# A blocked triangular inverse: the two lower levels in pairs of 64-row diagonal tiles, and the inverse stored folded

### Which function is being tuned?

```python
def step(state, inp):
    r_t, w_t, k_t, v_t, kk_t, a_t = inp
    sa = jnp.einsum('bhij,bhj->bhi', state, -kk_t)
    state = (state * w_t[:, :, None, :]
             + sa[..., :, None] * (kk_t * a_t)[:, :, None, :]
             + v_t[..., :, None] * k_t[:, :, None, :])
    return state, jnp.einsum('bhij,bhj->bhi', state, r_t)

_, o = lax.scan(step, state0, xs)        # over 4096 tokens
```

### What was edited?

At levels 0 and 1 nothing lies outside the two 64x64 diagonal blocks of X. So X is kept folded: for each of the 128 rows only the 64 columns of its own diagonal block (`X` is `[P, 2, CB, H, HC]`, and `folded(r)` gives the place of a 16x16 block). `below` and `joined` at these levels become two matmuls of 64 rows and 64 columns for each head, at the upper left and at the lower right of the array, with 32 moving columns each in place of one matmul of 128x128 with 64. The product T, the masks, the masked copy, the two transposes and the memset of X have half the columns. XT keeps its full width, since `last_corner` still writes its upper right quarter, but its lower left quarter is no longer written. `solve` therefore no longer uses XT as one 128x128 matrix: it is a matmul with the upper 64 rows (64x128) and one with the lower right tile (64x64) that adds to it, for each head.

```diff
-        X = sb("X", [P, 2, CB, H, C])
+        X = sb("X", [P, 2, CB, H, HC])
-        mN = sb("mN", [P, 2, HC], I32)
+        mN = sb("mN", [P, 2, HC // 2], I32)
...
+        def folded(r):
+            return slice(r.start % HC, r.start % HC + r.stop - r.start)
+
+        def left_half(t, l):
+            return t.rearrange("p h (b two x) -> p h b two x", two=2, x=DB << l)[:, :, :, 0, :]
+
+        def tile_rows(j):
+            return slice(j * HC, (j + 1) * HC)
+
+        def below_of(c, l):
+            return T[:, c, :, :] if l == NL - 1 else flat(T[:, c, :, :])[:, 0:H * HC // 2].rearrange("p (h t) -> p h t", h=H)
...
                 def t_out(b, l, c):
                     r = slice(HC, C) if l == NL - 1 else slice(0, P)
+                    w = HC if l == NL - 1 else HC // 2
                     past(act, t_mm, b, at(l, c))
-                    activate(flat(T[r, c, :, :]), bank[4 + c][r, 0:H * HC], ACT.Copy).then_inc(t_d.sem, 1)
+                    activate(flat(T[r, c, :, :])[:, 0:H * w], bank[4 + c][r, 0:H * w], ACT.Copy).then_inc(t_d.sem, 1)
...
 # below
                         if l < NL - 1:
-                            left = X[:, b % 2, c, h, :].rearrange("p (b two x) -> p b two x", two=2, x=DB << l)[:, :, 0, :]
-                            g = mm(bank[4 + c][:, h * HC:(h + 1) * HC], abr[:, b % 3, c, h, :], left, start=True, stop=True)
+                            left = left_half(X[:, b % 2, c, :, :], l)
+                            for j in range(2):
+                                r = tile_rows(j)
+                                g = mm(bank[4 + c][r, h * HC // 2:(h + 1) * HC // 2], abr[r, b % 3, c, h, r], left[r, h, :, :], start=True, stop=True)
...
 # joined
                         if l < NL - 1:
-                            g = mm(D[:, h * HC:(h + 1) * HC], XT[:, b % 2, c, h, :], T[:, c, h, :], start=True, stop=True)
+                            for j in range(2):
+                                r = tile_rows(j)
+                                g = mm(D[r, h * HC // 2:(h + 1) * HC // 2], XT[r, b % 2, c, h, 0:HC], below_of(c, l)[r, h, :], start=True, stop=True)
...
 # solve
+                    def upper(h):
+                        mm(bank_u[:, h * HD:(h + 1) * HD], XT[0:HC, n % 2, c, h, :], of(r1, h)[0:HC, :], start=(h == 0), stop=False, skip_group_check=True)
+
+                    upper(0)
                     for h in range(H):
-                        g = mm(bank_u[:, h * HD:(h + 1) * HD], XT[:, n % 2, c, h, :], of(r1, h), start=True, stop=True)
+                        if h + 1 < H:
+                            upper(h + 1)
+                        g = mm(bank_u[HC:C, h * HD:(h + 1) * HD], XT[HC:C, n % 2, c, h, 0:HC], of(r1, h)[HC:C, :], start=False, stop=True, skip_group_check=True)
...
 # start_inverse, widened
-                        nc.vector.transpose(XT[:, b % 2, c, :, :], X[:, b % 2, c, :, :]).then_inc(x_d.sem, 1)
+                        nc.vector.transpose(XT[:, b % 2, c, :, 0:HC], X[:, b % 2, c, :, :]).then_inc(x_d.sem, 1)
```

More of the change, by code:

```diff
@@ L1058, in inverted_in @@
                         r = slice(j * DB, (j + 1) * DB)
-                        sp.dma_start(X[r, b % 2, :, :, r].rearrange("p c h j -> p (c h) j"), m.DX[j].rearrange("g i j -> i g j"))\
+                        sp.dma_start(X[r, b % 2, :, :, folded(r)].rearrange("p c h j -> p (c h) j"), m.DX[j].rearrange("g i j -> i g j"))\
                             .then_inc(x_in.sem, 16)
@@ L1210, in _ @@
                     keep(f, 2 * nn - 1, [[2 * nn, nb], [0, 2 * nn]], -1)
-                    chain(nc.gpsimd.tensor_copy(mN[:, l, :].rearrange("p (b x) -> p b x", x=nn), f[:, :, 0:nn]))
+                    for j in range(2):
+                        r = tile_rows(j)
+                        chain(nc.gpsimd.tensor_copy(mN[r, l, :].rearrange("p (b x) -> p b x", x=nn), f[r, j * nb // 2:(j + 1) * nb // 2, 0:nn]))
                 pool.sem_inc(cst, 1)
@@ L1575, in below @@
                         if l < NL - 1:
-                            left = X[:, b % 2, c, h, :].rearrange("p (b two x) -> p b two x", two=2, x=DB << l)[:, :, 0, :]
-                            g = mm(bank[4 + c][:, h * HC:(h + 1) * HC], abr[:, b % 3, c, h, :], left, start=True, stop=True)
+                            left = left_half(X[:, b % 2, c, :, :], l)
+                            for j in range(2):
+                                r = tile_rows(j)
+                                g = mm(bank[4 + c][r, h * HC // 2:(h + 1) * HC // 2], abr[r, b % 3, c, h, r], left[r, h, :, :], start=True, stop=True)
                         else:
                             g = mm(bank[4 + c][HC:C, h * HC:(h + 1) * HC], abr[0:HC, b % 3, c, h, HC:C],
-                                   X[0:HC, b % 2, c, h, 0:HC], start=True, stop=True)
+                                   X[0:HC, b % 2, c, h, :], start=True, stop=True)
                     g.then_inc(t_mm.sem, 1)
@@ L1588, in joined @@
                         if l < NL - 1:
-                            g = mm(D[:, h * HC:(h + 1) * HC], XT[:, b % 2, c, h, :], T[:, c, h, :], start=True, stop=True)
+                            for j in range(2):
+                                r = tile_rows(j)
+                                g = mm(D[r, h * HC // 2:(h + 1) * HC // 2], XT[r, b % 2, c, h, 0:HC], below_of(c, l)[r, h, :], start=True, stop=True)
                         else:
-                            g = mm(D[0:HC, h * HC:(h + 1) * HC], T[HC:C, c, h, :], XT[HC:C, b % 2, c, h, HC:C], start=True, stop=True)
+                            g = mm(D[0:HC, h * HC:(h + 1) * HC], T[HC:C, c, h, :], XT[HC:C, b % 2, c, h, 0:HC], start=True, stop=True)
                     g.then_inc(d_mm.sem, 1)
@@ L1786, in start_inverse @@
                     for c in range(CB):
-                        nc.vector.transpose(XT[:, b % 2, c, :, :], X[:, b % 2, c, :, :]).then_inc(x_d.sem, 1)
+                        nc.vector.transpose(XT[:, b % 2, c, :, 0:HC], X[:, b % 2, c, :, :]).then_inc(x_d.sem, 1)
                 def halves(l):
-                    return mN[:, l, :].rearrange("p (b x) -> p b x", x=DB << l).unsqueeze(1).to_broadcast([P, H, P // (2 * DB << l), DB << l])
+                    return mN[:, l, :].rearrange("p (b x) -> p b x", x=DB << l).unsqueeze(1).to_broadcast([P, H, HC // (2 * DB << l), DB << l])
                 def widened(b, l, c):
                     past(dve, d_mm, b, at(l, c))
-                    D = bank[4 + c][:, H * HC:2 * H * HC]
-                    left = X[:, b % 2, c, :, :].rearrange("p h (b two x) -> p h b two x", two=2, x=DB << l)[:, :, :, 0, :]
+                    D = bank[4 + c][:, H * HC:H * HC + H * HC // 2]
+                    left = left_half(X[:, b % 2, c, :, :], l)
                     done(low_d, b, at(l, c), copy_if(left, halves(l), D.rearrange("p (h b x) -> p h b x", h=H, x=DB << l)))
                     if l == 0:
-                        g = nc.vector.transpose(XT[:, b % 2, c, :, :], X[:, b % 2, c, :, :])
+                        g = nc.vector.transpose(XT[:, b % 2, c, :, 0:HC], X[:, b % 2, c, :, :])
                     else:
@@ L1804, in widened @@
                             hi = slice(j * HC + 32, j * HC + 64)
-                            g = nc.vector.transpose(XT[lo, b % 2, c, :, hi], X[hi, b % 2, c, :, lo])
+                            g = nc.vector.transpose(XT[lo, b % 2, c, :, 32:HC], X[hi, b % 2, c, :, 0:32])
                     g.then_inc(x_d.sem, 1)
```

### What did one profiled run look like?

One profiled execution on the slowest core, in us unless ns is written; L12 is line 12 of the kernel. 1 busy time (PEld: TensorE's weight loads), 2 busy tenths in 40 slices (PEclk: granted clock), 3 DMA queues, 4 the chain that ended last, 5 costly groups with the idle time before them and its releaser, 6 DMA issues. The chain is left out here.

```text
span 1578.8 us, 29240 instructions; the slowest of 8 cores (1562.1 to 1578.8 us)
## 1 busy us (share of the span) xinstructions
PE 1396.2 (88%) x11499; PEld 1022.2 (65%) x11499; DVE 993.7 (63%) x1776; ACT 750.4 (48%) x1395; POOL 453.6 (29%) x599
## 2 busy tenths in 40 slices
PE   5786989899999999999983389999999993999987
PEld 5772555746474566646471278888888981788863
DVE  3697555445552556355524578889888843899872
ACT  1332323333333333333225657788788535577751
POOL 1012303212311303130103312132231201688952
PEclk9999999999999999999997568999999986899999
DMA  8951151224542162233143112222121104866201
GB/s 265 307 190 60 61 81 60 34 88 62 103 46 79 60 91 63 43 100 42 54 45 79 43 49 55 65 60 64 44 54 20 26 12 104 196 141 149 107 1 54
DMA packets 131285, 128.74 MB, mean 82 GB/s; under 512 B 82726, under 2 KB 109449, under 8 KB 126505
## 3 DMA queue, kind: packets, MB, share of 16 engines
q1 hardware_dynamic: 130925, 126.79, 33.2%
q0 software_dynamic: 224, 0.08, 0.2%
HBM read 90.83 MB, written 36.00 MB: 80 GB/s over the span
## 5 line engine op out<-in xcount | busy, mean ns | idle before, releaser
L500 PE MATMUL pmm<-hh,wh 128*128 128x512 f16 (+3 forms) x832 | 269.0, 335 | 14.5 <-DVE vst L691 9.1
L500 PE MATMUL pmm<-hl,wh 128*128 128x512 f16 (+3 forms) x832 | 268.8, 335 | 0.0
L500 PE MATMUL pmm<-hh,wl 128*128 128x512 f16 (+3 forms) x832 | 268.7, 335 | 0.0
L674 DVE RECIPROCAL stdb<-stdb 128x512 f32<-128x512 f32 (+1 forms) x48 | 122.4, 2550 | 135.4 <-ACT stdb L609 135.4
L770 POOL CAST stage<-qn 128x512 f16<-128x512 f32 (+1 forms) x48 | 24.1, 503 | 508.0 <-DVE qn L680 503.3
L2186 ACT ACTIVATE p<-psc,xb,sc 128x512 f32<-128x512 f32 x160 | 124.7, 781 | 60.5 <-PE psc L2268 59.7
L2161 POOL TENSOR_TENSOR plo<-p 128x512 f16<-128x512 f32 x120 | 139.4, 1187 | 19.7 <-ACT p L2186 19.5
L500 PEld LDWEIGHTS pmm<-hh,wh 128*128 128x128 f16 x832 | 83.0, 100 | 88.7 <-DVE vst L691 9.8
L500 PEld LDWEIGHTS pmm<-hl,wh 128*128 128x128 f16 x832 | 83.0, 100 | 76.0 <-issue 12.4
L500 PEld LDWEIGHTS pmm<-hh,wl 128*128 128x128 f16 x832 | 83.0, 100 | 68.9 <-issue 1.6
L2359 DVE TENSOR_REDUCE mx<-pm 128x1 f32<-128x512 f32 x160 | 104.4, 683 | 20.6 <-PE pm L2240 19.7
(11 more groups left out here) (380 smaller groups left out, 3533.4 us busy)
## 6 DMA issues: line engine op xcount, KB each, us to landing
xt<-in_x SPq DMA_DIRECT2D x32, 512.0 KB, 10.4
wst<-in_w_in SPq DMA_DIRECT2D x8, 1860.0 KB
adaw<-in_ada_w SPq DMA_DIRECT2D x8, 1536.0 KB
scratch_z<-stage SPq DMA_DIRECT2D x40, 256.0 KB, 2.1
scratch_v<-vst SPq DMA_DIRECT2D x32, 260.0 KB, 9.2
v<-scratch_v SPq DMA_DIRECT2D x8, 1040.0 KB
scratch_k<-stage SPq DMA_DIRECT2D x32, 256.0 KB, 2.5
zf<-scratch_z SPq DMA_DIRECT2D x16, 256.0 KB, 2.6
```

What stands on the lines that cost most here:

```text
L500: mm = nc.tensor.matmul(out, lhs(l, k), rhs(r, k), start=(k == 0 and c == 0), stop=(k == KT - 1 and c == 2))
L674: nc.vector.reciprocal(stdb[:, t], stdb[:, t]).then_inc(qk_rec, 1)
```

### How fast was the old version?

| | before |
|---|---|
| median of 2 runs | 1575.2 us (1572.6 to 1577.81) |
| the profiled execution | 1580.48 us |
| its span, slowest core (core 7) | 1578.8 us (cores 1562.1 to 1578.8) |
| PE busy | 1396.2 us (88%) |
| DVE busy | 993.7 us (63%) |
| ACT busy | 750.4 us (48%) |
| POOL busy | 453.6 us (29%) |

### What was predicted before the run?

The prediction took TensorE to bound the recurrence. Lower-level products would save 2.2 to 3.4 us a block, 35 to 54 us over 16 blocks, of which 27 us would stay: 1548 us, range 1527 to 1573.

### Faster or slower?

New time over old: 1.0465, so slower.

| | before | after |
|---|---|---|
| median | 1578.19 us (1572.6 to 1595.51, 10 runs) | 1653.52 us (1647.99 to 1693.9, 12 runs) |
| ratio to the kernel before | | 1.0465, 95% interval 1.0429 to 1.0500 |
| span of the profiled run, slowest core | 1578.8 us | 1646.4 us |
| mean granted clock by core | 0.936 to 0.943 | 0.884 to 0.896 |

The changed kernel is slower by 4.65%.

A forecast was written before the change was run, and what follows sets the result against it.

The forecast's parts named there:

- TensorE bounds the recurrence: In the recurrence, TensorE was taken as the limit: 155.3 of 160 us busy, against 141.9 for VectorE and 135.0 for ScalarE.
- Each group of products of a lower level falls from 0.88 us to 0.45 to 0.6: In the two lower levels, eight groups a block, each saving 0.28 to 0.43 us: 2.2 to 3.4 us a block.
- the way to 1601 us: Lower levels: opposite corners do not overlap, groups cost 0.2 us more, 1.6 us a block; chance 0.04 for over 2% slower.
- The solve hides the small tile behind the 64x128 product, no gain and perhaps 0.1 us lost: In the solve, 64x128 weights stay for each head and hide the small tile: no gain, perhaps 0.1 lost.
- About 27 us of the saving stay, as ScalarE's work stands between: Over 16 blocks, 27 us of 35 to 54 stay; ScalarE keeps nearly 19 us a block, its copies between product pairs.
- VectorE's transposes halve and its masked copies shrink, which saves nothing directly: On VectorE in the recurrence, transposes of 711 ns should halve and masked copies shrink, with no direct saving.
- The sum was made at full clock throughout: In the recurrence, busy times were read at full clock and 35 to 54 us summed over 16 blocks, without a clock term.

### Why was the prediction wrong?

The forecast was 1548 us, 1.7% faster than the 1575.2 us that it started from; measured were 1653.5 us, 4.65% slower than the kernel before beside it. The main cause is TensorE's granted clock. In the changed kernel it was 0.78 to 0.81 on the mean from 1020 to 1260 us, where the kernel before had 1.00 on every core, and it was 0.50 in the last two steps of the recurrence. Fifteen steps of TensorE's list went from 349.3 to 426.4 us at mean clocks of 0.97 and 0.75.

Point by point:

- *TensorE bounds the recurrence.* Right. It is busy 411 of 426 us in the 15 steps after the change, 339 of 349 before.
- *Each group of products of a lower level falls from 0.88 us to 0.45 to 0.6.* Right at full clock: 0.53 us. Opposite corners of the array do overlap (the two tiles of a pair start within 7 ns, a pair every 58 ns), so the way to 1601 us that the prediction named as strongest was not what happened.
- *The solve hides the small tile behind the 64x128 product, no gain and perhaps 0.1 us lost.* Wrong, and by much. It went from 0.98 to 2.19 us a chunk. With the four upper products ahead of the four lower tiles, in place of alternating, it took 1.64 us, so 0.55 us are the changes of shape; the rest is that 64x128 products cost what 128x128 ones do (1.03 us against 0.98) and that the lower tiles add their own 0.61 us. This 2.4 us a step ate nearly all of the 2.8 us that the products saved. In the changed kernel with whole-array matmuls added that nothing reads, a step took 24.75 us at full clock; less the 1.36 us of that work it is 23.4, against 23.73 before. By this estimate the change would be some 5 us faster over the 16 blocks at full clock, or less where the added work only filled time in which TensorE waited. With the solve's products grouped by shape, three steps in a row at full clock took 21.3, 22.7 and 23.3 us, where the kernel before had 22.3, 23.7 and 24.3: in that order the changed kernel is the faster one, step by step, as long as the clock is full.
- *About 27 us of the saving stay, as ScalarE's work stands between.* The mechanism was there: with the tiles alone a step at full clock saved 1.0 of 2.8 us and TensorE waited for ScalarE's gates, squares and copies. Its size was 1.0 us a step, not 1.7.
- *VectorE's transposes halve and its masked copies shrink, which saves nothing directly.* Nearly: a transpose went from 711 to 445 ns, a masked copy from 426 to 285. With the old solve and these shorter operations the kernel took 1.0385 times the time of before, with the old solve and the old storage 1.0289, in intervals that overlap; no gain is seen.
- *The sum was made at full clock throughout.* This is the step that failed and turned the sign: the sum has no term for the clock. The prediction read the clock of the kernel before and carried it over to a kernel whose instructions use less of the array. With the new solve alone, and the lower levels as before, the kernel took 1.1047 times the time of before, and in that run one core had a clock of 0.54 in a stretch where TensorE was busy 40.00 of 40 us. With the tiles of the lower levels alone, and the old solve, it took 1.0289 times. So each half of the change is enough to bring the clock down. With 24 matmuls a step added to the changed kernel, which nothing reads and which fill the whole array, the clock rose to 0.87 to 0.91 and the ratio was 1.0388, for all the added work; with the same number on 64x64 tiles it stayed at 0.77 to 0.80 and the ratio was 1.0767.

What this shows and what it does not: that the clock's fall is the loss is shown. With the solve grouped by shape the steps at full clock are 0.9 to 1.0 us shorter than before, a later one at a clock of 0.59 took 34.25 us where the kernel before took 24.78, and the kernel as a whole is 3.85% slower; and in one run of the kernel with the new solve alone two cores differ by 86 us, with the clocks 0.855 and 0.903. That TensorE has to be idle for it is refuted: in that run the clock fell from full to half within one microsecond slice (1089 to 1090) of a stretch of 54 us in which TensorE never paused. That the share of the array in use matters is shown by the pair of kernels with added work, up to the other shape of the small ones and the chip, which was not the same. That emptying the array at changes of shape is not the main reason follows from the same pair: the large matmuls leave every such change in place, and the clock rose. That it plays no part is not shown: with the solve grouped by shape, which has fewer such changes and the same products, the clock was 0.80 to 0.87 in place of 0.78 to 0.81. How the chip weighs the two was not measured.

One result speaks against the share of the array as the whole rule. The kernel with the new solve alone keeps the full 128x128 products of the lower levels, so it uses more of the array than the changed kernel, and its clock was lower on seven of eight cores (0.67 to 0.77 against 0.78 to 0.81). What makes the clock fall is therefore known only in part.

The losses of the two halves do not add up to that of the whole (10.5 and 2.9 against 4.65%). Part of an explanation, only argued, is that at the lower clock the old full products are the dearer ones: in the kernel with the tiles alone a group of tiles took 1.00 us there and eight full products 1.89 us, so a kernel that has the tiles loses less when the clock is low.

### What carries over to other kernels?

A kernel bound by TensorE that runs at full clock has that clock as part of its budget: before products are cut into smaller pieces of the array, ask whether what is left still keeps the array in use, and look at the granted clock of the stretch first when such a change disappoints. Cutting a product by rows saved nothing here where the upper half ran by itself (1.03 us against 0.98), and 0.35 us of 0.88 where two tiles at opposite corners ran at the same time. Products of one shape should stand together: alternating two shapes cost 0.55 us for 16 instructions. When the clock is the loss, work saved does not bring it back: the kernel with the grouped solve saved 1 us a step at full clock and stayed 3.85% slower. Of all the kernels here, the one before, with the larger and apparently wasteful products, stayed the fastest.

### What did the runs show of the hardware that had not been expected?

- The granted clock fell to its lower level with TensorE busy 40.00 of 40 us, and stayed there for nearly whole steps (a mean of 0.55 over 31.34 us).
- Cores that run the same program differ in it: 0.67 to 0.86 from 1020 to 1260 us in the kernel with the new solve alone, spans of 1659.7 to 1745.7 us.
- Added work cost nothing that can be seen: with 24 matmuls a step that nothing reads, 1.36 us of work, the ratio was 1.0388 in place of 1.0465. The intervals overlap, so a gain is not shown.
- Pairs of 64x64 tiles at opposite corners, with 32 moving columns in fp32, run at 33 ns each (1.05 us for 32), the two of a pair starting within 7 ns, while eight 64x128 products on the same rows run no faster than 128x128 ones.
